# Products of one weight block: both halves of the tokens by turns, or one half after the other

## The diff under test

The loop over the two halves moves from the innermost place to the outermost. The same products are formed, each half still in the order of rows and parts. A call with eight rows forms 24 products into the bank of the first half, then 24 into that of the second; a call with one row forms three and three.

```diff
-                for n, k in enumerate(ks):
-                    for r, (w, xx) in enumerate(((wh, xh), (wh, xl), (wl, xh))):
-                        for a in range(2):
+                for a in range(2):
+                    for n, k in enumerate(ks):
+                        for r, (w, xx) in enumerate(((wh, xh), (wh, xl), (wl, xh))):
                             ins = mm(dst[:, a], w[:, m, at + n], xx[:, k, a * TH:(a + 1) * TH],
                                      start=first and n == 0 and r == 0,
                                      stop=last and n == len(ks) - 1 and r == 2)
```

## The computation

```python
h = rms_norm(x, ln1)
q_a, k_a, v_a, q_r, k_r, v_r, g_r, gate_a, gate_r = split(h @ w_in)
br_a = window_attention(q_a, k_a, v_a) @ w_br_a
br_r = (group_norm(retention(q_r, k_r, v_r)) * silu(g_r)) @ w_br_r
x = x + (sigmoid(gate_a) * br_a + sigmoid(gate_r) * br_r) @ w_o
h2 = rms_norm(x, ln2)
# PEER: 8 heads choose 16 of 16384 single-neuron experts for each token
a = gelu(h2 @ u_tab.T) * gate        # the kernel forms all 16384
x = x + a @ v_tab
x = x + sigmoid(rms_norm(x, ln_ple) @ w_ple_gate) * (p @ w_ple_proj)
y = rms_norm(x, ln_final)
```

## Baseline

| | |
|---|---|
| median of 3 runs | 4856.42 us (4854.12 to 4861.29) |
| the profiled execution, time and span | 4856.07 us, 4854.5 us |
| TensorE matmul busy | 4796.5 us (99%), 33,385 matmuls |
| TensorE weight load busy | 4715.4 us (97%), 33,385 loads |
| VectorE, ScalarE, GpSimd busy | 2698.2, 1244.6, 1224.8 us |
| products of line 1821 | 25,152 of 288 columns |
| products of line 2301 | 6,144 of 416 columns |
| granted TensorE clock, mean | 0.993 |

### Its profile

One profiled execution on the slowest core, in us unless ns is written; L12 is line 12 of the kernel. 1 busy time (PEld: TensorE's weight loads), 2 busy tenths in 40 slices (PEclk: granted clock), 3 DMA queues, 4 the chain that ended last, 5 costly groups with the idle time before them and its releaser, 6 DMA issues.

```text
span 4854.5 us, 85039 instructions
## 1 busy us (share of the span) xinstructions
PE 4796.5 (99%) x33385; PEld 4715.4 (97%) x33385; DVE 2698.2 (56%) x5056; ACT 1244.6 (26%) x1633; POOL 1224.8 (25%) x896
## 2 busy tenths in 40 slices
PE   8999999999999999999999999999999999999997
PEld 8999999989999999999999999999999999999997
DVE  7644442234326799366666300000799999999844
ACT  4113432133222122211111122222222222222332
POOL 1000000010000034333333444444533333333310
PEclk9999999999999999999999999999999999999999
DMA  6553355445544443344554543323888888888522
GB/s 217 163 166 102 126 158 163 143 151 174 185 125 135 150 132 116 109 173 169 177 182 169 175 146 104 106 104 135 308 305 312 306 302 314 305 305 313 177 78 91
DMA packets 505927, 882.43 MB, mean 182 GB/s; under 512 B 34064, under 2 KB 365856, under 8 KB 483488
## 3 DMA queue, kind: packets, MB, share of 16 engines
q1 hardware_dynamic: 184128, 468.24, 28.6%
q0 software_dynamic: 51328, 278.08, 15.1%
q10 hardware_dynamic: 270336, 134.25, 9.9%
HBM read 796.17 MB, written 220.46 MB: 209 GB/s over the span
## 4 chain that ended last, share of the span: by engine, by line
PE 94%; DVE 2%; DMA 1%; issue 1%; ACT 1%; ACTq 0%; POOL 0%; DVEq 0%; SPq 0%; POOLq 0%
PE PS L1821 67%; PE PS L2301 22%; PE PS L2274 1%; DMA v_raw<-in_w 0%; DVE w_lo L1030 0%; PE PS L2218 0%; PE PS L1929 0%; PE PS L1955 0%; DMA w_raw<-in_w 0%; ACT w_hi L632 0%; DVE h_lo L1054 0%; PE PS L2062 0%; ACTq L667 0%; PE PS L1943 0%; DVE ss L1060 0%
## 5 line engine op out<-in xcount | busy, mean ns | idle before, releaser
L1821 PE MATMUL PS<-h_hi,w_hi 128*128 128x288 f32 x7808 | 1698.3, 299 | 19.2 <-DVE h_lo L1054 10.5
L1821 PE MATMUL PS<-h_hi,w_lo 128*128 128x288 f32 x7808 | 1677.2, 297 | 0.0
L1821 PE MATMUL PS<-h_lo,w_hi 128*128 128x288 f32 x7808 | 1677.0, 297 | 0.0
L1821 PEld LDWEIGHTS PS<-h_hi,w_hi 128*128 128x128 f32 x7808 | 1258.8, 190 | 50.9 <-issue 34.6
L1821 PEld LDWEIGHTS PS<-h_lo,w_hi 128*128 128x128 f32 x7808 | 1263.3, 190 | 0.0
L1821 PEld LDWEIGHTS PS<-h_hi,w_lo 128*128 128x128 f32 x7808 | 1263.2, 189 | 0.0
L632 ACT ACTIVATE w_hi<-w_raw 128x1024 fp32r<-128x1024 f32 x522 | 553.6, 1061 | 2440.4 <-PE PS L1821 2421.6
L541 POOL TENSOR_TENSOR w_lo<-w_raw,w_hi 128x1024 fp32r<-128x1024 f32 x254 | 621.2, 2446 | 1423.8 <-ACT w_hi L632 1423.8
L1030 DVE TENSOR_TENSOR w_lo<-w_raw,w_hi 128x1024 fp32r<-128x1024 f32 x270 | 333.7, 1236 | 519.2 <-ACT w_hi L632 515.5
L1649 DVE TENSOR_TENSOR af<-gl,g_in 128x416 f32<-128x416 f32 x128 | 76.5, 597 | 553.8 <-DMA g_in<-gate_scr 553.8
L2301 PE MATMUL PS<-a_hi,w_hi 128*128 128x416 f32 x1024 | 359.0, 351 | 3.0 <-DVE a_lo L1657 2.9
(11 more groups left out here) (310 smaller groups left out, 5006.4 us busy)
## 6 DMA issues: line engine op xcount, KB each, us to landing
w_raw<-in_w SPq DMA_DIRECT2D x652, 512.0 KB, 3.8
v_rows<-in_w ACTq DMA_DIRECT2D x512, 256.0 KB, 3.7
v_raw<-in_w SPq DMA_DIRECT2D x128, 512.0 KB, 7.7
act_scr<-gsp POOLq DMA_DIRECT2D x128, 288.0 KB, 3.5
gate_scr<-g_st POOLq DMA_DIRECT2D x13, 2048.0 KB, 8.6
gl<-act_scr SPq DMA_DIRECT2D x32, 832.0 KB, 5.6
g_in<-gate_scr SPq DMA_DIRECT2D x32, 832.0 KB, 10.4
spill_scr<-spill POOLq DMA_DIRECT2D x40, 288.0 KB, 4.9
```

The costliest lines, as they stand in the source:

```text
L1821: ins = mm(dst[:, a], w[:, m, at + n], xx[:, k, a * TH:(a + 1) * TH], start=first and n == 0 and r == 0, stop=last and n == len(ks) - 1 an ...
```

## A guess before measuring

The prediction took TensorE's matmuls to bound the kernel. Bank and weight changes were expected to sum to zero, giving 4857 us, between 4843 and 4885; chances were faster 0.10, within 0.2% 0.70, slower 0.20.

## Measured

About level: a run takes 0.28% less time than it did.

The changed kernel takes 4844.07 us (4842.06 to 4847.85, 10 runs), the kernel before 4860.47 us (4854.12 to 4864.47, 10 runs) beside it: a ratio of 0.9972, with a 95% interval of 0.9964 to 0.998. It is faster by 0.28%, about 16 us. The forecast was no change. The two profiled executions of the table lie 8.6 us apart, less than the medians.

A forecast was written before the change was run, and what follows sets the result against it.

The forecast's parts named there:

- TensorE is the bound, so what a product of line 1821 costs counts in full: TensorE's matmul chain ended last, the changed line holding 67% of it; any cost change per product counts 25,152 times.
- Every product has its own weight load, so nothing is lost with the repeated weights: In the changed line, 7,808 loads serve 7,808 products of one kind, so giving up neighbouring equal weights loses nothing.
- 0.28 and 0.26 us for two products: Old-order start spacings, read as repeated weights and a change of weights; claimed no price for a change.
- Swapping banks costs nothing, and staying in one costs at most 2.2 ns: Line 2301, staying in a bank, takes 15.4 ns beyond its columns; line 1821, swapping, takes 13.2 ns.
- The rival that gave 4912 us: Accumulating into one bank at once again costs 2.2 ns for 25,152 products, 55 us; slower had chance 0.20.
- The likely sum is zero: For the whole kernel, bank and weight changes together cost nothing; a time within 0.2% was given 0.70.
- two things move: In the changed line, neighbours accumulate into one PSUM bank for 24 products, and their weights differ more often.
- The 13.2 ns: Line 1821's time per product beyond its columns: 133.2 ns measured against 120 ns for 288 columns at 2.4 GHz.

## Review

### Why the prediction was wrong

The prediction said 4857 us, and gave 0.70 to a change within 0.2% and 0.10 to a faster kernel. It had four steps.

**TensorE is the bound, so what a product of line 1821 costs counts in full: right.** The changed line's products took 133.2 ns each and take 132.4 ns now, in a stretch that holds nothing else, and the kernel came down from 4860.47 to 4844.07 us. With all products of the line at the faster pace (both halves replaced by the first) it took 4825.84 us.

**Every product has its own weight load, so nothing is lost with the repeated weights: right.** 7,808 loads for 7,808 products of one kind stand in the profiles of before and after. With the new order of the weights, and both runs of 24 on columns that bring no gain, the kernel took 4861.15 us, a ratio of 1.0006 (0.9997 to 1.0016) to the kernel before. One reading behind this step was off: of the two spacings in the timeline before that were read as one with repeated weights and one across a change (0.28 and 0.26 us for two products), both end in a change of weights. The next pair there keeps its weights, from 2000.71 us to the start of this line, and takes 0.27 us, so the conclusion stands:

```profile
2000.98 0.42 PE L1821 MATMUL PS<-h_lo,w_hi 128*128 128x288 f32 x2
```

**Swapping banks costs nothing, and staying in one costs at most 2.2 ns: right, and by runs now.** With the old order of halves and 24 products into one bank the kernel took 4857.7 us, a ratio of 1.0 (0.999 to 1.0009) to the kernel before. With the new order and banks by turns it took 4845.56 us, as the changed kernel. The rival that gave 4912 us, with those 2.2 ns as the price of the bank, falls with that. (Its time lay above 4885 us, the upper end of the stated range, though a slower kernel was given 0.20.)

**"The likely sum is zero": wrong.** The step that failed is the claim that two things move, the bank and the weights. A third moves: which columns of the tokens neighbouring products stream. The 13.2 ns that a product of line 1821 took beyond the 120 ns reckoned for its 288 columns at 2.4 GHz were held for a fixed part, because lines 1821 and 2301 both show something near it. It is not fixed. It depends on where in memory the streamed columns lie, and the old order, with the two halves by turns, went from one kind of start to the other with every product.

The main cause of the measured gain: the 24 products that stream the first half of the tokens without a break take 3155 to 3161 ns in place of 3200 ns, some 1.7 ns less per product, while those of the second half keep 3201 to 3202 ns. The halves differ in where their rows start: the second half starts 1152 bytes behind the first, which is 128 bytes more than a multiple of 256. With both runs of 24 on columns 128 bytes behind the first half's start, the kernel took 4861.15 us, no faster than before; 256 bytes behind, it took 4822.71 us. Exchanging the order of the halves left the time at 4845.84 us, and the first half stayed the fast one. Added up over the two traces, the starts of the line's products lie 12.0 us closer together, of 16.4 us between the medians; the rest is not traced to a place. So the change helps only because half of its runs happen to start well.

How much of it comes out depends on the length of the run: where a call has one row, and three products of one half stand between three of the other, the stretch from 2100 to 2700 us holds 4546 matmuls in place of 4537, and where it has eight rows, the stretch from 2800 to 3300 us holds 3776 in place of 3752. Short calls as such are no hindrance: with every product on the first half's columns, the first of these stretches holds 4591.

The Trainium skill, in the section "Back-to-back issue gap" of "TensorE: Matmul & The Clock Gate", gives the isolated gap of a product as its columns at 2.4 GHz and about 2.5 ns; an estimate by that page would be 122.5 ns for 288 columns. The products here are not isolated, as each has a weight load of its own, and the trace stands above that figure: 133.2 ns before, and 131.7 ns (3160 / 24) with the better start.

What stays open is how TensorE loses the time, and whether the start or the end of the streamed columns counts. The loss is not spread evenly: in the kernel before, from 2800 to 3400 us, every fourth product starts 139 to 141 ns after its neighbour and the other three 130 to 133 ns. With both runs on the first half's columns the long step is 135 ns and the others are 130 or 131 ns. The weights come in a period of six products there and of three here, so this step of four does not follow them.

The start alone doesn't settle the pace: the kernel before, with halves by turns, ran some calls faster still. Its timeline, three pairs of products in a row and the start of a fourth:

```profile
25.12 0.42 PE L1821 MATMUL PS<-h_hi,w_hi 128*128 128x288 f32 x2
25.38 0.42 PE L1821 MATMUL PS<-h_lo,w_hi 128*128 128x288 f32 x2
25.64 0.42 PE L1821 MATMUL PS<-h_hi,w_lo 128*128 128x288 f32 x2
25.90 0.29 PE L1821 MATMUL PS<-h_hi,w_hi 128*128 128x288 f32 x1
```

Two products take 0.26 us there, 130 ns each. The line kept that pace from 20.6 to 39.0 us, from 155.7 to 167.9 us and from 4617.2 to 4629.4 us; from 2800 to 3400 us it goes at 133.3 ns. With halves by turns and 24 products into one bank, the same pace stood from 185.8 to 260.5 us. So something besides the start has a part in it, and the runs don't show what. No run here tried to hold that pace.

### What to carry to other kernels

Where TensorE is the bound, read the pace from starts, separately for each operand that a loop alternates between; a "fixed" part per product may hang on where an operand starts. When a streamed operand is cut into pieces, measure the pace at each piece's start, and see that every piece has the better start within 256 bytes (here a cut at 256 or 320 columns, or rows laid out for it, in place of 288). Starting alike is not enough: with both runs 128 bytes on, the kernel was no faster than before. Where the starts must differ, keep products with the better one together in long runs. That layout itself was not tried here; the run with all products on the first half's columns was 33 us faster than before, but left half the tokens out.

### What the runs showed of the hardware that was not expected

- The start of the streamed columns within 256 bytes moves the pace of products of 288 columns: 24 of them take 3160 ns at the one start and 3200 ns 128 bytes behind it, and 3160 ns again 256 bytes behind it.
- The start behind is no slower than the two by turns: from 2800 to 3300 us, one good start in every two products gained nothing before (3200 ns for 24), and runs of three gained little (4546 matmuls in place of 4537 in 600 us).
- Which PSUM bank a product adds into, the same as its neighbour or the other, moved nothing that shows: with halves by turns and 24 products into one bank, a ratio of 1.0 (0.999 to 1.0009) to the kernel before.
